# The first modulation blocks of a diffusion layer, regrouped and split between TensorE and VectorE

### What does this kernel compute?

```python
def adaln(cvec, w_mod, b_mod):
    mod = jax.nn.silu(cvec) @ w_mod + b_mod
    return jnp.split(mod[:, None, :], 6, axis=-1)

def layer(x, cvec, attend, latent, st_f, st_b, w_mod, b_mod, norm1_g, norm2_g, w_in, b_gate,
          q_g, k_g, ml_g, w_out, w_up, conv_w, conv_b, w_down):
    sh1, sc1, g1, sh2, sc2, g2 = adaln(cvec, w_mod, b_mod)
    h = rmsnorm(x, norm1_g) * (1 + sc1) + sh1
    out, ak, av, st_f, st_b = mixer(h, w_in, b_gate, q_g, k_g, ml_g, w_out, attend, latent, st_f, st_b)
    x = x + g1 * out
    h = rmsnorm(x, norm2_g) * (1 + sc2) + sh2
    x = x + g2 * conv_ffn(h, w_up, conv_w, conv_b, w_down)
    return x, ak, av, st_f, st_b
```

### What does the change do?

The first four blocks now hold shift and scale of two feature tiles each. They are not stored anew: a load takes 256 of the 512 columns of four stored slices. The blocks are loaded between the projection weights. In each of them TensorE adds up the slices of even k in a row, VectorE those of odd k, and `mod_columns` adds both. The products of the near tokens go in another order: four token tiles in the first six feature tiles, the fifth tile whole at the end.

```diff
-MOD_ON_TENSOR = (1, 3)
+PARTED = 4
...
+def load_order():
+
+    out = []
+    for b in range(PARTED):
+        first = 0 if b == 0 else 2 * b + 2
+        out.extend(("m", b, k) for k in range(KT))
+        out.extend(("w", i) for i in range(first, 2 * b + 4))
+    done = set(out)
+    return out + [e for e in STREAM if e not in done]
+
+
+ORDER = load_order()
+STORED = {e: n for n, e in enumerate(STREAM)}
+PLACE = {e: n for n, e in enumerate(ORDER)}
...
-    return k // 4 * 2 * 4 + part * 4 + k % 4 if part in (SC1, SH1) else part * KT + k
-
-
-MOD_ON_VECTOR = [b for b in range(MOD_BLOCKS) if b not in MOD_ON_TENSOR]
-
-
-def mod_turn(b):
-
-    return (MOD_ON_TENSOR if b in MOD_ON_TENSOR else MOD_ON_VECTOR).index(b)
...
+def on_tensor(b, k):
+
+    return b < PARTED and k % 2 == 0
+
+
+def mod_count(b, k):
+
+    return b * KT // 2 + k // 2 + 1 if b < PARTED else PARTED * KT // 2 + (b - PARTED) * KT + k + 1
...
+            e, to = ORDER[2 * q], self.raw_at(2 * q, 2)
+            if e[0] == "m" and e[1] < PARTED:
+                at, n = STORED["m", e[1] // 2 * 2, e[2]], BLK // 2
+                to = to.rearrange("p s (h n) -> p (s h) n", h=2)
+                sp.dma_start(to, self.io["stream"][:, at:at + 4, e[1] % 2 * n:e[1] % 2 * n + n]).then_inc(self.raw_in[PAIR_SLOT[q]], 16)
+            else:
+                at = STORED[e]
+                sp.dma_start(to, self.io["stream"][:, at:at + 2, :]).then_inc(self.raw_in[PAIR_SLOT[q]], 16)
...
-            w.load(sp, PLACE["m", 3, 2] + 1)
+            w.load(sp, PLACE["m", PARTED - 1, KT - 1] + 1)
...
             def mod_slices(b, ks):
 
                 for k in ks:
+                    if b and k == 0:
+                        pe.wait_ge(mod_read, b)
                     raw = w.wait_raw(pe, ("m", b, k))
-                    pe.matmul(mod_row_bank(b), csilu[:, k:k + 1], raw, start=(k == 0), stop=(k == KT - 1)).then_inc(w.mod_taken, 1)
+                    pe.matmul(mod_row_bank(b), csilu[:, k:k + 1], raw, start=(k == 0), stop=(k == KT - 2)).then_inc(w.mod_taken, 1)
 
             def mod_columns(*blocks):
 
                 if blocks[0]:
                     pe.wait_ge(mod_read, blocks[0])
-                if blocks[-1] == MOD_ON_TENSOR[1]:
-                    pe.wait_ge(mod_row, 2)
                 for b in blocks:
-                    if b in MOD_ON_TENSOR:
-                        pe.wait_ge(mod_row, mod_turn(b) + 1)
-                    else:
-                        pe.wait_ge(w.mod_used, (mod_turn(b) + 1) * KT)
-                    row = b in MOD_ON_TENSOR
+                    pe.wait_ge(w.mod_used, mod_count(b, KT - 1))
+                    if b < PARTED:
+                        pe.wait_ge(mod_row, b + 1)
                     for j in range(4):
                         at = slice(j * P, (j + 1) * P)
-                        part = mod_rows[mod_turn(b)][:, at] if row else acc[mod_turn(b) % 2][:, at]
-                        mm = pe.matmul(mod_out((b,))[0][:, j:j + 1], part, ones[0:1 if row else P, 0:1], start=True, stop=True)
+                        to = mod_out((b,))[0][:, j:j + 1]
+                        if b < PARTED:
+                            pe.matmul(to, mod_rows[b % 2][:, at], ones[0:1, 0:1], start=True, stop=False)
+                        mm = pe.matmul(to, acc[b % 2][:, at], ones[:, 0:1], start=(b >= PARTED), stop=True)
                     mm.then_inc(cols_done, 1)
...
-            mod_slices(1, range(KT))
-            mod_columns(0, 1)
+            mod_slices(0, range(0, KT, 2))
+            mod_columns(0)
...
-            first, rest = range(KT // 2), range(KT // 2, KT)
-            pe.wait_ge(mod_read, 2)
-            row_at = {(0, 2): [0], (0, 4): [1], (1, 1): [2], (1, 3): [3], (1, 4): [4], (2, 0): [5], (2, 2): [6], (2, 3): [7]}
-            for k in first:
+            rest = range(KT - 2, KT)
+            pe.wait_ge(mod_read, 1)
+            for k in range(KT):
                 gates_near(k)
-                for t in range(NT):
-                    token_tile(MV, t, kv_bank(t), False, [k])
-                    mod_slices(3, row_at.get((k, t), []))
-                if k == 2:
-                    mod_columns(2, 3)
-            for k in rest:
-                gates_near(k)
-                mm = token_tile(MV, 0, kv_bank(0), False, [k])
-                if k < KT - 1:
-                    token_tile(MV, 1, kv_bank(1), False, [k])
-            mm.then_inc(kv_done, 1)
-            token_tile(MV, 1, kv_bank(1), False, [KT - 1]).then_inc(kv_done, 1)
+                for t in range(2 if k in rest else NT - 1):
+                    mm = token_tile(MV, t, kv_bank(t), False, [k])
+                    if k == KT - 1:
+                        mm.then_inc(kv_done, 1)
+                    elif k not in rest:
+                        b = k // 2 + 1
+                        if k % 2 == 0 and t:
+                            mod_slices(b, [2 * t - 2])
+                        elif (k % 2, t) == (1, 0):
+                            mod_slices(b, [KT - 2])
+                        elif (k % 2, t) == (1, 1):
+                            mod_columns(b)
+            for t in range(2, NT - 1):
+                token_tile(MV, t, kv_bank(t), False, rest).then_inc(kv_done, 1)
             far_sums()
-            for t in range(2, NT):
-                token_tile(MV, t, kv_bank(t), False, rest).then_inc(kv_done, 1)
+            token_tile(MV, NT - 1, kv_bank(NT - 1), False).then_inc(kv_done, 1)
...
-            for k in range(KT // 2):
-                high_near(k)
-                if k < 2:
-                    w.act(act, range(2 + 2 * k, 4 + 2 * k))
-            mod_row_out(3)
-            w.act(act, range(6, 7))
-            for k in range(KT // 2, KT):
-                high_near(k)
-                if k < KT - 1:
-                    w.act(act, [k + 3])
-                j = k - KT // 2
+            high_near(0)
+            w.act(act, range(1, 3))
+            high_near(1)
+            w.act(act, range(3, 4))
+            for b in range(1, PARTED):
+                mod_row_out(b)
+                high_near(2 * b)
+                w.act(act, [2 * b + 2])
+                high_near(2 * b + 1)
+                w.act(act, [2 * b + 3])
+            for j in range(KT // 2):
...
-                dve.wait_ge(gained, part + 1)
-
-            mod_block(0, range(KT // 2))
+                dve.wait_ge(gained, b + 1)
+
+            mod_block(0, [1, 3])
             dve.wait_ge(rstd_done, 1)
-            for k in range(KT // 2):
-                mod_block(0, [KT // 2 + k])
-                norm(k)
+            norm(0)
+            mod_block(0, [5])
+            norm(1)
+            norm(2)
+            mod_block(0, [7])
+            norm(3)
+            gain_of(0)
             w.dve(dve, range(1))
-            gain_of(0)
             low_near(0)
             w.dve(dve, range(1, 3))
             low_near(1)
             w.dve(dve, range(3, 4))
-            mod_block(2, range(2))
-            low_near(2)
-            w.dve(dve, range(4, 6))
-            mod_block(2, range(2, 3))
-            low_near(3)
+            mod_block(1, [1, 3])
             norm(4)
-            mod_block(2, range(3, 6))
-            norm(5)
-            mod_block(2, range(6, KT))
-            norm(6)
-            norm(7)
-            gain_of(1)
-            w.dve(dve, range(6, 7))
-            for k in range(KT // 2, KT):
-                low_near(k)
-                if k < KT - 1:
-                    w.dve(dve, [k + 3])
-                add_far(k - KT // 2)
+            mod_block(1, [5, 7])
+            for b in range(1, PARTED):
+                if b < PARTED - 1:
+                    norm(b + 4)
+                gain_of(b)
+                low_near(2 * b)
+                w.dve(dve, [2 * b + 2])
+                if b + 1 < PARTED:
+                    mod_block(b + 1, [1])
+                low_near(2 * b + 1)
+                w.dve(dve, [2 * b + 3])
+                if b + 1 < PARTED:
+                    mod_block(b + 1, [3, 5, 7])
+                if b == 1:
+                    norm(7)
+            for j in range(KT // 2):
+                add_far(j)
             dve.wait_ge(h_lo_near, KT)
```

More of the change, by code:

```diff
@@ L108 @@
 STREAM = stream_order()
-PLACE = {e: n for n, e in enumerate(STREAM)}
+def load_order():
[9 more added lines that the diff above has]
+PLACE = {e: n for n, e in enumerate(ORDER)}
 SPLITS = sum(1 for e in STREAM if e[0] == "w")
@@ L150, in mod_at @@
 def mod_at(part, k):
-    return k // 4 * 2 * 4 + part * 4 + k % 4 if part in (SC1, SH1) else part * KT + k
-MOD_ON_VECTOR = [b for b in range(MOD_BLOCKS) if b not in MOD_ON_TENSOR]
-def mod_turn(b):
-    return (MOD_ON_TENSOR if b in MOD_ON_TENSOR else MOD_ON_VECTOR).index(b)
+    return k // 2 * 4 + part * 2 + k % 2 if part in (SC1, SH1) else part * KT + k
+def on_tensor(b, k):
+    return b < PARTED and k % 2 == 0
+def mod_count(b, k):
+    return b * KT // 2 + k // 2 + 1 if b < PARTED else PARTED * KT // 2 + (b - PARTED) * KT + k + 1
 class Links:
```

(59 more changed lines are left out.)

### Where does the old version spend its time?

The page is one execution under the profiler, slowest core; times in us unless marked ns, Lnnn a source line. Parts: engine busy times, 40 slices in busy tenths (PEclk is TensorE's granted clock), DMA queues, the critical chain, the costliest instruction groups (busy, mean ns, idle before and its releaser), DMA issues. The chain is left out here.

```text
span 463.9 us, 7414 instructions; the slowest of 8 cores (454.2 to 463.9 us)
## 1 busy us (share of the span) xinstructions
PE 436.4 (94%) x2705; PEld 370.8 (80%) x2705; DVE 331.2 (71%) x625; ACT 217.7 (47%) x404; POOL 67.6 (15%) x98
## 2 busy tenths in 40 slices
PE   1777999999999999999997998999999999999997
PEld 0315468788888899888886885689989999999997
DVE  1368549939859989876733568745389999998962
ACT  3315044606211476334214445645588786877730
POOL 0000020000000100125004762450201110111000
PEclk9997989999999999999999999999999999999999
DMA  7879976805214888946464997505697777788501
GB/s 196 290 211 298 327 223 202 235 0 182 92 39 143 243 305 251 330 128 235 146 223 119 147 211 231 171 2 182 214 284 282 268 270 272 249 295 252 204 1 52
DMA packets 28707, 92.84 MB, mean 200 GB/s; under 512 B 3124, under 2 KB 6068, under 8 KB 28672
## 3 DMA queue, kind: packets, MB, share of 16 engines
q1 hardware_dynamic: 28080, 90.54, 63.0%
q0 software_dynamic: 592, 1.84, 1.4%
HBM read 90.41 MB, written 1.96 MB: 199 GB/s over the span
## 5 line engine op out<-in xcount | busy, mean ns | idle before, releaser
L897 DVE SCALAR_TENSOR_TENSOR pj_mod_acc<-raw_slices,keep_csilu,pj_mod_acc 128x512 f32<-128x512 f32 x70 | 52.6, 751 | 16.4 <-DMA raw_slices<-in_stream 10.5
L264 DVE TENSOR_TENSOR low_slices<-raw_slices,high_slices 128x512 fp32r<-128x512 f32 x58 | 36.3, 687 | 0.8 <-ACT high_slices L257 0.8
L283 DVE TENSOR_TENSOR late_low_slices<-more_raw_slices,late_high_slices 128x1024 fp32r<-128x1024 f32 x27 | 32.1, 1217 | 5.0 <-ACT late_high_slices L276 4.5
L257 ACT ACTIVATE high_slices<-raw_slices 128x512 fp32r<-128x512 f32 x58 | 33.1, 627 | 3.4 <-PE pj_spare L292 1.1
L283 DVE TENSOR_TENSOR late_low_slices<-raw_slices,late_high_slices 128x1024 fp32r<-128x1024 f32 x25 | 29.9, 1219 | 5.2 <-ACT late_high_slices L276 4.7
L292 PE MATMUL keep_acc<-fi_h,late_high_slices 128*128 128x296 f32 x120 | 30.9, 343 | 0.0
L292 PE MATMUL fi_acc<-fi_h,late_high_slices 128*128 128x296 f32 x120 | 30.8, 343 | 0.0
L276 ACT ACTIVATE late_high_slices<-more_raw_slices 128x1024 fp32r<-128x1024 f32 x27 | 27.3, 1047 | 4.9 <-PE keep_acc L292 2.8
L276 ACT ACTIVATE late_high_slices<-raw_slices 128x1024 fp32r<-128x1024 f32 x25 | 25.7, 1049 | 6.0 <-DMA raw_slices<-in_stream 2.9
L289 PE MATMUL keep_acc<-fi_h,late_low_slices 128*128 128x148 f32 x120 | 27.3, 234 | 1.0 <-DVE late_low_slices L283 1.0
L289 PE MATMUL fi_acc<-fi_h,late_low_slices 128*128 128x148 f32 x120 | 27.2, 233 | 0.0
(11 more groups left out here) (357 smaller groups left out, 1219.6 us busy)
## 6 DMA issues: line engine op xcount, KB each, us to landing
raw_slices<-in_stream SPq DMA_DIRECT2D x113, 512.0 KB, 5.8
more_raw_slices<-in_stream SPq DMA_DIRECT2D x38, 512.0 KB, 6.9
mx_bias<-in_bias SPq DMA_DIRECT2D x8, 384.0 KB, 4.2
tokens<-in_xT SPq DMA_DIRECT2D x4, 640.0 KB, 11.2
tokens<-in_xT SPq DMA_DIRECT2D x4, 384.0 KB, 11.5
keep_mix<-in_x_own SPq DMA_DIRECT2D x1, 592.0 KB
mx_state<-in_start SPq DMA_DIRECT2D x1, 516.0 KB, 5.7
out_new_state<-mx_state SPq DMA_DIRECT2D x1, 516.0 KB
```

Of the source, the lines that this page charges most:

```text
L257: act.activation(self.parts(i)[0], raw, ACT.Copy).then_inc(self.hi_act, 1)
L264: dve.tensor_tensor(lo, self.raw_at(PLACE["w", i]), hi.bitcast(F32), ALU.subtract).then_inc(self.lo_dve, 1)
L283: eng.tensor_tensor(lo, self.raw_at(PLACE["w", LATE_PAIRS[q]], 2), hi.bitcast(F32), ALU.subtract).then_inc(self.late_lo, 1)
L897: dve.scalar_tensor_tensor(out=to, in0=raw, scalar=csilu[:, k:k + 1], in1=to, op0=ALU.mult, op1=ALU.add).then_inc(w.mod_used, 1)
```

### How long did it take before?

| what | value |
|---|---|
| time, median of 3 runs (lowest to highest) | 463.52 us (463.52 to 464.74) |
| time of the profiled execution | 466.11 us |
| its span, slowest core (all cores) | 463.9 us (454.2 to 463.9) |
| mean granted clock of the cores | 0.978 to 0.989 |
| TensorE busy | 436.4 us (94%) |
| VectorE busy | 331.2 us (71%) |
| ScalarE busy | 217.7 us (47%) |
| read and written | 92.84 MB, 200 GB/s on average |

### What did the forecast say?

TensorE, gapless from first near product to far tokens, was taken as the bound. Terms -5.7 + 3.8 + 4.0 + 3.2 + 0.5 + 1.0 = +6.8, less 1.5, gave +5.3: from 463.5 to 468.8 us, range 463 to 474.

### Faster or slower?

The edit cost 4.2% of the run time.

The changed kernel takes 482.34 us in the median of 3 runs (479.75 to 486.52), against 463.52 us before: a ratio of 1.042, with a 95% interval of 1.034 to 1.050. It is 18.8 us slower. The profiled execution took 479.75 us, and its slowest core, core 1 as before, has a span of 477.8 us.

The account below looks back on a forecast made before the run.

Parts of the forecast that it names:

- the far tokens' norm chain: Before the far tile: 5.5 us of filler instead of 8.5, VectorE still on blocks 4 and 5; 1 us allowed.
- Earlier start: Ahead of the first near product: 8 modulation slices needed, not 16; first product near 33 us, 5.7 us earlier.
- Four more row slices in the stretch: TensorE's gapless stretch: 12 row slices instead of 8, at 0.95 us each, adding 3.8 us.
- Columns: TensorE's gapless stretch: three parted blocks at 2.0 us each where columns took 2.0 us before, adding 4.0 us.
- Half clock behind the columns: TensorE after a block's columns: about 1.6 us lost to half clock, maybe three times now, adding 3.2 us.
- Waits for the next near tile: Between columns and next low part: 2.6 us with only 1.4 us of products between; 0.5 us for three together.
- The 1.5 us taken off for overlaps: On the whole sum: slow spells may overlap waits or not all come, so 1.5 us less.
- The loads in small pieces: Modulation loads: pieces shrink from 4 KB to 1 KB; no row prices that, so nothing was put.

### Why was the prediction wrong?

The prediction forecast a slower kernel, 468.8 us in a range of 463 to 474; it measured 482.34 us. The direction was right, and most of the terms named something that did happen, but nearly all sizes were off and one effect was missed. The step that failed worst is the far tokens' norm chain. The forecast gave it 1.0 us; it cost 5.9 us on the slowest core, a wait of 2.96 us and then a far tile of which more than half ran at half clock (a granted clock of 0.5).

The main cause of the outcome: before the change, TensorE had no gap between its first product of near tokens and its first of far tokens, and the change puts more TensorE work and more waits into just that stretch. It grew from 52.5 to 70.1 us in the median of the 8 cores, while the start ahead of it became only 4.4 us shorter. Of the 17.3 us by which it grew on the slowest core, 10.3 are added TensorE work (row slices and columns), 4.2 are waits, 1.4 are half clock, and 1.3 stay open. With VectorE adding up all slices of blocks 1 to 3, and no row slices on TensorE there, the stretch was 58.1 us; with VectorE also doing the far tokens' norm chain ahead of its blocks 4 and 5 it was 54.5 us, and that kernel took 0.5% longer than the one before (0.1 to 0.9%).

Point by point, on core 1, the slowest in both traces:

- Earlier start, forecast 5.7 us from a first product near 33 us: it came at 31.05 us, 7.6 us earlier. Two errors met here. VectorE and TensorE had the sums of block 0 ready at 24.6 us and not at 28.1, but its column products took 3.8 us, most of it at half clock, and not 2.0. And core 1 had been the latest of all; on the median core the gain is 4.4 us, and core 2 even began 0.4 us later than before. The forecast took the start of the slowest core for that of all eight, which had spread over 31.9 to 38.7 us.
- Four more row slices in the stretch (a row slice is one slice of modulation weights that TensorE adds up), forecast 3.8 us: with the passage into and out of it a slice costs 1.15 us, not 0.95, so 4.6 us. The forecast took 0.95 us from a row of 7.38 us for seven slices, but that is 1.05 us each, with the first of them at half clock; 0.95 us is the time from a slice's start to the next product's, without the 0.2 us that the products around it lose. With all twelve row products of blocks 1 to 3 cut to 64 of 512 columns the stretch was 8.8 us shorter.
- Columns (the small products that turn a block's sums into shift and scale), forecast 4.0 us: 5.7 us. The forecast priced a parted block at twice four products, 2.0 us. It costs 2.6 us, and there are three of them (7.8 us against 2.05 before). In them products with one row and with 128 rows take turns and add into the same output, where before they came in two groups of their own; which of the two makes them dearer was not tried. With the products of TensorE's rows left out in blocks 1 to 3 the stretch was 5.1 us shorter.
- Half clock behind the columns, forecast 3.2 us for three times: in the stretch 21 products of 512 columns ran at half clock on this core against 14 before, at 0.20 us each 1.4 us more. It came after two of the three blocks on this core and on five others, and after all three on cores 0 and 7. With the products of TensorE's rows left out it came after none, on any core.
- Waits for the next near tile, forecast 0.5 us: 1.3 us (4.22 us of idle time in the stretch, less the 2.96 of the far tile).
- Far chain, forecast 1.0 us: a wait of 2.96 us, and then half clock until about 107 us, by which the far tile took 12.60 us and not 9.71, so 5.9 us together. The forecast saw that VectorE would still be on blocks 4 and 5 but did not add up how long: their twelve slices end at 99 us, 5 us after the far norm factor was ready. It did not see at all that the clock may fall with such a wait. With the far chain moved ahead of most of these slices the wait and the half clock were gone on all cores, and the stretch 3.3 us shorter.
- The 1.5 us taken off for overlaps had no ground in any row. Its reason was that slow spells may overlap waits or not all come. They did not all come, which is counted above with the half clock; what an overlap gave was not measured.

The measured terms give -7.6 + 4.6 + 5.7 + 1.4 + 1.3 + 5.9 = 11.3 us of the 12.6 us by which this core ends the far tile later; 1.3 us in the stretch and 1.3 us after the far tile are assigned to nothing. That makes 13.9 us between the two traced executions. The 18.8 us of the result are a difference of medians: the traced execution of the kernel before was 2.6 us above its median (466.11 against 463.52), that of the changed kernel 2.6 us below its median (479.75 against 482.34). The median core lost more than core 1, 17.1 us, since its start before had not been as late.

The loads in small pieces, which the forecast left without a price, cost nothing in the stretch: with pieces of 4 KB it was 70.1 us as well.

The clock's part in this agrees with the Trainium skill, "TensorE: Matmul & The Clock Gate", Part 1, by which TensorE's clock is held down unless activity releases it. In the changed kernel waits of 2.9 to 3.6 us for the far tile came with half clock on six cores, and waits of 1.3 us on the other two did not. The length of the wait alone does not decide it: with VectorE adding up blocks 1 to 3 alone, waits of 1.9 and 2.0 us on two cores were followed by half clock, and one of 3.2 us on a third was not.

### What carries over to other kernels?

Work done while an engine is still waiting for its start can be nearly free; moved behind the start, into a stretch without a gap, it costs its full time. Count what a regrouping moves across that border, and how often it repeats small steps there, before counting what it starts earlier. When a stage's order changes, walk the other engines' queues up to the next hand-over, since a wait there is paid twice if the clock falls. A start read from the slowest core overstates what the median core can win, and a start read from one execution can be off by more than the gain.

### What did the runs show of the hardware?

- Column products with one row and with 128 rows in turn take 2.42 us for 16 (44.10 to 46.52), and 1.93 us for 16 when eight of each kind follow one another (63.06 to 64.98 before). In the first case each pair also adds into one output, so the order alone is not shown to be the reason.
- After a wait of 2.96 us TensorE ran at half clock for 6 us, though it had been busy at full clock for 14 us before it (from about 83.4 us); after a wait of 0.90 us, at 49.05, it kept full clock. In the five traces of the changed kernel and its edits that have a wait for the far tile, on eight cores each, 31 of the 33 waits of 1.9 to 3.8 us came with half clock just before or behind their end, and none of the 7 of 1.1 to 1.6 us did.
- A row slice between other products costs 1.15 us where its own two passes take 0.95 up to the next product; cut to 64 of 512 columns, 0.20 us up to the next product, it still leaves the gap of about 0.2 us around it.
- The start of the first near product spread over 6.8 us between the cores before (31.9 to 38.7) and over 1.8 us after. The smaller spread does not come from having half as many modulation slices ahead of it: with the same work ahead, the kernel without the products of TensorE's rows spread over 7.1 us (30.0 to 37.1). Why the cores differ was not tried.
- Before, TensorE ran at half clock behind the columns on four of eight cores (2.05 us of small products), after on all eight (2.6 us a block, three blocks), and with 1.03 us of them a block on none. With VectorE adding up blocks 1 to 3 alone the columns were as short, but TensorE waited up to 2.4 us for the sums ahead of them, and half clock came back in the stretch on every core.
